# A one-core decoder layer: gate projections and convolution norm ahead of attention, table load inside the expert loop

**Profile.** How to read it: one execution, slowest core, us unless ns; L and a number is a source line. 1 busy time by engine, 2 the same in 40 slices (tenths; PEclk the granted TensorE clock), 3 DMA queues, 4 the chain that set the end, 5 groups by cost and what they waited for, 6 DMA issues and landing times.

```text
span 1907.2 us, 24704 instructions
## 1 busy us (share of the span) xinstructions
PE 1721.4 (90%) x7558; PEld 1356.4 (71%) x7558; DVE 1522.4 (80%) x1668; ACT 1230.0 (64%) x1533; POOL 386.8 (20%) x324
## 2 busy tenths in 40 slices
PE   6991779998599999999999999999999999999977
PEld 5870458853377777777777777777777777777746
DVE  2599852212699999999999999999999999999943
ACT  3442542211278787787878778777877877787752
POOL 2691224400211111111111111111111111111100
PEclk9995779999699999999999999999999999999999
DMA  7220002084299999993999769399999999999821
GB/s 281 102 89 0 1 1 88 18 304 165 81 353 377 373 360 367 377 362 101 371 372 362 257 229 354 104 371 372 360 368 378 358 363 377 371 358 368 295 66 44
DMA packets 133552, 491.12 MB, mean 258 GB/s; under 512 B 6676, under 2 KB 7316, under 8 KB 133462
## 3 DMA queue, kind: packets, MB, share of 16 engines
q1 hardware_dynamic: 121094, 445.02, 61.3%
q0 software_dynamic: 11856, 43.52, 8.6%
q10 hardware_dynamic: 576, 2.23, 0.4%
HBM read 464.54 MB, written 26.21 MB: 257 GB/s over the span
## 4 chain that ended last, share of the span: by engine, by line
DVE 39%; issue 29%; PE 23%; ACT 4%; ACTq 2%; DMA 1%; DVEq 1%; POOL 0%; SPq 0%; POOLq 0%
PE ps L1316 20%; DVE UTr L1243 17%; DVE R1r L1243 7%; DVE X L1260 3%; DVE X L1256 2%; DVE X L1255 2%; ACT R2r L891 2%; PE ps L1548 2%; DVE X L1265 1%; DVE Xr L1249 1%; PE ps L1573 1%; DVE R L1015 1%; ACTq L883 1%; ACTq L882 1%; DVE mx L1032 1%
## 5 line engine op out<-in xcount | busy, mean ns | idle before, releaser
L1243 DVE TENSOR_TENSOR UTr<-ring,R2r 128x1024 fp32r<-128x1024 f32 x560 | 650.9, 1218 | 69.0 <-ACT R2r L891 68.2
L1316 PE MATMUL ps<-R2r,R4r 128*128 128x512 f32 x1960 | 639.6, 396 | 5.7 <-DVE UTr L1243 5.7
L891 ACT ACTIVATE R2r<-ring 128x1024 fp32r<-128x1024 f32 x560 | 565.4, 1052 | 50.8 <-PE ps L1316 50.8
L1316 PE MATMUL ps<-UTr,R4r 128*128 128x512 f32 x1120 | 438.2, 391 | 0.0
L1316 PEld LDWEIGHTS ps<-R2r,R4r 128*128 128x128 f32 x1960 | 366.5, 188 | 91.4 <-DVE Xr L1249 11.2
L1316 PE MATMUL ps<-R1r,R4r 128*128 128x512 f32 x1400 | 386.4, 390 | 0.0
L1243 DVE TENSOR_TENSOR R1r<-ring,R1r 128x1024 fp32r<-128x1024 f32 x280 | 329.6, 1217 | 0.4
L1316 PEld LDWEIGHTS ps<-R1r,R4r 128*128 128x128 f32 x1400 | 262.8, 188 | 55.4
L891 ACT ACTIVATE R1r<-ring 128x1024 fp32r<-128x1024 f32 x280 | 283.1, 1047 | 10.8 <-PE ps L1316 10.7
L1316 PEld LDWEIGHTS ps<-UTr,R4r 128*128 128x128 f32 x1120 | 210.8, 188 | 45.3
L627 POOL CAST sel_c<-sel_tab 128x128 fp32r x35 | 88.3, 2524 | 620.9 <-PE ps L1316 620.9
(11 more groups left out here) (238 smaller groups left out, 1742.8 us busy)
## 6 DMA issues: line engine op xcount, KB each, us to landing
ring<-in_w_gate_up SPq DMA_DIRECT2D x128, 2048.0 KB, 11.2
ring<-in_w_down SPq DMA_DIRECT2D x64, 2048.0 KB, 9.8
ring<-in_w_in SPq DMA_DIRECT2D x9, 2048.0 KB, 9.6
ring<-in_w_o SPq DMA_DIRECT2D x2, 2048.0 KB, 8.5
ring<-in_w_ple_gate SPq DMA_DIRECT2D x2, 2048.0 KB, 13.5
X<-in_x SPq DMA_DIRECT2D x4, 512.0 KB, 6.8
ring<-in_w_attn_out SPq DMA_DIRECT2D x1, 2048.0 KB, 7.7
ring<-in_w_conv_out SPq DMA_DIRECT2D x1, 2048.0 KB, 7.7
```

Source lines behind the costliest of these rows:

```text
L891: nc.scalar.activation(w_hi[p % NB], raw_piece(p), ACT.Copy).then_inc(hi_ready, 1)
L1243: nc.vector.tensor_tensor(w_lo[p % NB], raw_piece(p), w_hi[p % NB].bitcast(F32), ALU.subtract).then_inc(lo_ready, 1)
L1316: return nc.tensor.matmul(o, a, b, start=start, stop=stop, **kw)
```

**Timings so far.**

- time, median of 3 (lowest to highest): 1910.08 us (1908.21 to 1910.47)
- the profiled execution: time, span: 1909.04 us, 1907.2 us
- mean granted clock of TensorE: 0.96
- busy: TensorE, VectorE, ScalarE, GpSimd: 90%, 80%, 64%, 20%
- chain that ended last: VectorE 39%, issue 29%, TensorE 23%, ScalarE 4%
- VectorE's weight subtraction in the loop (L1243 into UTr), idle before it: 69.0 us, of which 68.2 until ScalarE's copy
- table load at L903: 35 times, 1283 ns each

**Task.**

```python
u = rms_norm(h, g_mix)
q, k, v, c_in, gate_a, gate_b = split(u @ w_in)        # 512, 512, 512, 1024, 1024, 1024 columns
a = diff_attention(q, k, v, lam, lam_init, g_subln) @ w_attn_out     # 4 heads, causal
b = conformer_conv(c_in, ...) @ w_conv_out   # GLU, causal depthwise conv of 31 taps, LayerNorm, SiLU
m = sigmoid(gate_a) * a + sigmoid(gate_b) * b
h = h + m @ w_o
h = h + moe(rms_norm(h, g_ffn), ...)         # top 4 of 32 experts, clamped SwiGLU, blocks of 128 rows
h = h + (p @ w_ple) * sigmoid(rms_norm(h, g_ple) @ w_ple_gate)
return rms_norm(h, g_final)
```

**Change tried.** The 16 gate tiles (8 for each gate) are projected on their own: ten between the projections and attention, five in thirds in attention's steps, one behind it. ScalarE copies each into two ring slots (`g_keep`), where four wide Sigmoids are later done in place. The convolution's mean, centring, variance, root, SiLU and split stand among and behind the first ten gate tiles, ahead of attention. GpSimd's last ten taps go with the gate pieces. Branch tiles then run alone, over four pairs of banks. The ring's slots and the order of the loads follow. In the expert loop the dummy Sigmoid moves from the start of the block to a place between the copies of pieces 9 and 10.

```diff
-    slots = [0, 1, 2, 3, 0, 1, 2, 3, 0, 1, 2, 1, 2]
+    slots = [0, 1, 2, 3, 0, 1, 0, 1, 0, 1, 0, 4, 2]
...
+    GA, GZ = 10, 15
...
 sync:
+                if name == "wo0":
+                    sp.wait_ge(gate_mm, NG)
+                if name == "wo1":
+                    sp.wait_ge(m_ready, KD // 2)
...
-            for c in (4, 5, 3, 0, 1, 2):
+            for c in (0, 1, 3, 5, 4, 2):
...
 gpsimd:
-                if n_piece == 19:
-                    for j in LATE_TAPS:
+                if n_piece >= 22:
+                    for j in LATE_TAPS[2 * (n_piece - 22):2 * (n_piece - 22) + 2]:
                         tap(j)
...
 scalar:
+            def keep_gate(g):
+                act.wait_ge(gate_mm, g + 1)
+                q, c = g // 4, g % 4
+                nc.scalar.activation(g_keep[q // 2][:, q % 2, c, :], ps[:, gate_bank(g), :], ACT.Copy)\
+                    .then_inc(gate_out, 1)
+                d_hi_out(22 + g)
+
+            for g in range(GA):
+                keep_gate(g)
+                for j in LATE_TAPS[2 * g:2 * g + 2]:
+                    product(j)
+                if g == GA - 3:
+                    act.wait_ge(conv_c, CT)
+                    for t in range(CT):
+                        nc.scalar.activation(sg[:, t, :], conv[:, t, :], ACT.Square).then_inc(conv_sq, 1)
+            act.wait_ge(conv_var, 1)
+            nc.scalar.activation(ex[:, 0, 0, :], ps[:, 3, :], ACT.Sqrt, ...).then_inc(conv_sd, 1)
+            (conv Sigmoid and conv_hi copies, as they stood behind attention)
...
             for i in range(NI + 3):
...
-                if i < 5:
-                    for j in LATE_TAPS[2 * i:2 * i + 2]:
-                        product(j)
+                if i % 3 == 2 and GA + i // 3 < GZ:
+                    keep_gate(GA + i // 3)
...
+            for g in range(GZ, NG):
+                keep_gate(g)
             (o_hi copies)
+            for half in range(2):
+                for c in range(2):
+                    act.wait_ge(gate_out, 8 * half + 4 * c + 4)
+                    part = g_keep[half][:, c, :, :]
+                    nc.scalar.activation(part, part, ACT.Sigmoid).then_inc(gates_sig, 1)
+            for k in range(2, KD):
+                d_hi_out(20 + NG + k)
...
-                    nc.scalar.activation(gs[:, 1:2], epsc[:, 0:1], ACT.Sigmoid)
                     hi(0, 1, 2, 3, 4, 5)
                     results_out(b)
-                    hi(6, 7, 8, 9, 10, 11, 12, 13)
+                    hi(6, 7, 8, 9)
+                    nc.scalar.activation(gs[:, 1:2], epsc[:, 0:1], ACT.Sigmoid)
+                    hi(10, 11, 12, 13)
                     sig(0)
...
 vector: mean, centring, reciprocal, scaling, SiLU and conv_lo move from behind
 attention's step 8 and its end to directly behind the taps; then
             for k in range(KD):
-                b = 4 * ((k + 1) % 2)
-                dve.wait_ge(gates_sig, 2 * k + 2)
+                b = 2 * (k % 4)
+                dve.wait_ge(gates_sig, 2 * (k // 4) + 2)
                 dve.wait_ge(branch, k + 1)
-                link(nc.vector.tensor_tensor(mT[:, k, :], ex[:, k % 2, 0, :], ps[:, b + 2, :], ALU.mult))
+                ga, gb = (g_keep[k // 4][:, c, k % 4, :] for c in range(2))
+                link(nc.vector.tensor_tensor(mT[:, k, :], ga, ps[:, b, :], ALU.mult))
...
 tensor:
+            def gate_tile(g, steps=range(3)):
+                if steps[0] == 0 and g >= 2:
+                    pe.wait_ge(gate_out, g - 1 if g < GA else g)
+                by_channels(20 + g, gate_bank(g), gate_mm, steps)
+
+            for g in range(GA):
+                gate_tile(g)
+                if g == GA - 4:
+                    pe.wait_ge(conv_tap, TAPS * (CT - 1))
+                    pe.wait_ge(pool_tap, TAPS - 1)
+                    (four matmuls with ones: the mean) .then_inc(conv_mean, 1)
+                if g == GA - 2:
+                    pe.wait_ge(conv_sq, CT)
+                    (four matmuls with ones: the variance) .then_inc(conv_var, 1)
+            pe.wait_ge(gate_out, GA)
...
             for i in range(NI + 3):
                 if i < NI:
                     score(i)
+                if i < 3 * (GZ - GA):
+                    if i == 0:
+                        pe.wait_ge(conv_sd, 1)
+                    gate_tile(GA + i // 3, range(i % 3, i % 3 + 1))
...
+            for g in range(GZ, NG):
+                gate_tile(g)
             (o turns)
             for k in range(KD):
-                if k >= 1:
-                    if k == 1:
-                        pe.wait_ge(o_split, H)
-                    gate_pair(k)
-                b = 4 * ((k + 1) % 2)
+                b = 2 * (k % 4)
+                if k >= 4:
+                    pe.wait_ge(m_ready, k - 3)
```

More of the change, by code:

```diff
@@ L74, in trunk_layer @@
              ("k", cols(w_in_v, 1)), ("v", cols(w_in_v, 2)),
-             ("ga0", cols(w_in_v, 5)), ("gb0", cols(w_in_v, 7)), ("ao", w_ao_v), ("co", w_co_v),
-             ("ga1", cols(w_in_v, 6)), ("gb1", cols(w_in_v, 8)),
+             ("ga0", cols(w_in_v, 5)), ("gb0", cols(w_in_v, 7)),
+             ("ga1", cols(w_in_v, 6)), ("gb1", cols(w_in_v, 8)), ("ao", w_ao_v), ("co", w_co_v),
              ("wo0", cols(w_o_v, 0)), ("wo1", cols(w_o_v, 1))]
     at = {name: i for i, (name, _) in enumerate(dense)}
-    slots = [0, 1, 2, 3, 0, 1, 2, 3, 0, 1, 2, 1, 2]
+    slots = [0, 1, 2, 3, 0, 1, 0, 1, 0, 1, 0, 4, 2]
     uses = [slots.count(s) for s in range(SLOTS)]
@@ L89, in trunk_layer @@
     pieces = [(name, c) for name in ("conv_a", "conv_g", "q", "k", "v") for c in range(4)]
-    for k in range(KD):
-        pieces += [(f"ga{k // 4}", k % 4), (f"gb{k // 4}", k % 4), ("ao co", k)]
+    NG = 2 * KD
+    pieces += [(name, c) for name in ("ga0", "gb0", "ga1", "gb1") for c in range(4)]
+    pieces += [("ao co", k) for k in range(KD)]
+    GA, GZ = 10, 15
     with ExitStack() as ctx:
@@ L125, in trunk_layer @@
         o_tok = X[:, 0:2048].rearrange("p (t d) -> p t d", t=TB)
+        g_keep = [ring[:, s, :].rearrange("p (c k s) -> p c k s", c=2, k=4) for s in (2, 3)]
         o_hi = Xr[:, 2048:4096].rearrange("p (h s) -> p h s", h=H)
@@ L304, in trunk_layer @@
         o_out = sem("o_out")
-        gate_a = sem("gate_a")
-        gates = sem("gates")
+        gate_mm = sem("gate_mm")
+        gate_out = sem("gate_out")
         o_split = sem("o_split")
@@ L392, in tap_batch, with gate_bank @@
             return range(2 * (n - 10) + 1, 2 * (n - 10) + 3)
+        def gate_bank(g):
+            return 4 + g % 2 if g < GA else 3
         LATE_TAPS = range(tap_batch(19)[-1] + 1, TAPS)
@@ L482, in _ @@
                     sp.dma_start(x_sb, x_t).then_inc(x_again, 16)
-            for c in (4, 5, 3, 0, 1, 2):
-                if uses[c]:
+            for c in (0, 1, 3, 5, 4, 2):
+                if uses[c] and c != 3:
                     sp.wait_ge(*used_up[lies_in(c, len(dense))])
                 else:
-                    sp.wait_ge(gates, KD)
+                    sp.wait_ge(m_ready, KD)
                 sp.dma_start(chunk_slot(c), expert_chunk(0, c)).then_inc(ring_in[c], 16)
@@ L687, in d_hi_out @@
                     act.wait_ge(proj, 20)
-                elif n > 21:
-                    act.wait_ge((gate_a, gates, branch)[(n - 22) % 3], (n - 22) // 3 + 1)
+                elif 21 < n < 22 + NG:
+                    act.wait_ge(gate_mm, n - 21)
+                elif n >= 22 + NG:
+                    act.wait_ge(branch, n - 21 - NG)
                 for w, to, k in piece(n):
@@ L745, in _ @@
                     d_hi_out(21)
+            def keep_gate(g):
[13 more added lines that the diff above has]
+            act.wait_ge(conv_var, 1)
+            nc.scalar.activation(ex[:, 0, 0, :], ps[:, 3, :], ACT.Sqrt, bias=epsc[:, 0:1], scale=1.0 / CW)\
+                .then_inc(conv_sd, 1)
+            for t in range(CT):
+                act.wait_ge(conv_n, t + 1)
+                nc.scalar.activation(sg[:, t, :], conv[:, t, :], ACT.Sigmoid,
+                                     bias=cvec[:, t, TAPS + 2:TAPS + 3],
+                                     scale=cvec[:, t, TAPS + 1:TAPS + 2]).then_inc(conv_ready, 1)
+            for t in range(CT):
+                act.wait_ge(conv_out, t + 1)
+                nc.scalar.activation(conv_hi[:, t, :], conv[:, t, :], ACT.Copy).then_inc(conv_hi_ready, 1)
             nc.scalar.activation(lame[:, :], lam2[:, :], ACT.Exp).then_inc(lam_exp, 1)
@@ L809, in _ @@
                 nc.scalar.activation(o_hi[:, h, :], ps[:, h, :], ACT.Copy).then_inc(o_out, 1)
[L810 to L814, removed]
-                b = 4 * ((k + 1) % 2)
[L816 to L821, removed]
-                for c in range(2):
[L823 to L827, removed]
+            for half in range(2):
+                for c in range(2):
+                    act.wait_ge(gate_out, 8 * half + 4 * c + 4)
[3 more added lines that the diff above has]
+                d_hi_out(20 + NG + k)
             act.wait_ge(m_ready, KD)
```

(54 more changed lines are left out.)

**Effect.** The kernel needs nearly the same time, 0.45% more.

| | before | after |
|---|---|---|
| time, median (lowest to highest) | 1910.08 us (1908.21 to 1913.06) | 1918.93 us (1917.74 to 1919.66) |
| ratio after to before, 95% interval | | 1.0045 (1.003 to 1.0059) |
| span of the profiled execution | 1907.2 us | 1917.1 us |
| mixer's products done (end of the stretch of branch tiles) | 397.1 us | 379.8 us |
| table loads in the expert loop | 35 | 70 |

The kernel became 0.45% slower.

What follows compares the result with a forecast made beforehand. Before attention TensorE waits for VectorE's taps; behind the norms and turns, 528 matmuls fill TensorE for 122.75 us. From 1910 us, -22 in the mixer and +6 in the expert loop gave 1894 us, range 1870 to 1914.

Steps and rivals of the forecast that it cites:

- The load at the start is worth almost nothing: Start of each expert block: the 1.5 us saved by moving the table load are spent again waiting at piece 10.
- A single load ahead of piece 10 would cost 0.2 us per block: Expert loop: loading ahead of piece 10 makes VectorE wait there; +0.2 us per block, 35 blocks, +6 us.
- The mixer: Part ahead of the expert loop: -97 us after attention, +66 ahead of it, +9 inside, -22 us in sum.
- end of the taps: Ahead of attention: gate pieces bring GpSimd back while some 50 taps are left; taps end at 198 us, not 177.
- convolution norm, now ahead of attention: Behind the taps: the norm's chain, mean to split, takes some 45 us; attention starts at 243 us instead of 177.
- attention, with five gate tiles in it: Inside attention: five gate tiles add 27 us of TensorE, mostly into its gaps, and the centring leaves; about +9 us.
- norms, turns, gate and branch tiles behind attention: After attention: 336 gate matmuls leave (78 us), about 10 of the convolution norm's 28.7 us stay; saves about 97 us.
- The other side: Taps and norm chain 20 us longer from GpSimd's traffic, table load 0.5 us per block (+17): about 1925 us; slower 0.14.

**Why the prediction was wrong.**

It forecast 1894 us as the sum of -22 us in the mixer and +6 us in the expert loop (0.2 us in 35 blocks, which is 7); 1918.93 us was measured, with -17 us in the mixer and some +25 us in the loop.

**The load at the start is worth almost nothing: right.** The argument was that ScalarE's copies wait for TensorE later in the block, so what is saved at the start is lost there. Without any load in the loop VectorE waited 0.71 instead of 1.98 us at the start, but the kernel took 1907.33 against 1909.45 us (ratio 0.9989, 0.9978 to 1.0001), when 1.3 us in each of 35 blocks would have been 45. The copies of pieces 9 to 13 came every 1.36 us, each released by TensorE.

**A single load ahead of piece 10 would cost 0.2 us per block: right in kind, too small.** A kernel that really had one load per block, at that place, took 1920.75 against 1909.45 us (ratio 1.0053, 1.0035 to 1.0072), 11.3 us or 0.32 us per block. So the place alone was bad, and two loads per block, with 25 us, more than doubled it. Where a second load fell into ScalarE's wait for VectorE, directly ahead of the block's first Sigmoid, the kernel took 1911.7 us, ratio 1.0013 (1.0002 to 1.0023).

**The mixer: right in kind, nearly right in sum, partly by luck.** Forecast -22 us. With the dummy back at its place the kernel took 1893.34 against 1911.9 us (ratio 0.9899, 0.9881 to 0.9917); in the traces the mixer's products were done 17.3 us earlier. By terms:

| stretch | forecast | trace |
|---|---|---|
| end of the taps | +21 | +30 |
| convolution norm, now ahead of attention | +45 | +43.5 |
| attention, with five gate tiles in it | +9 | +1.6 |
| norms, turns, gate and branch tiles behind attention | -97 | -92.3 |

The sum is nearer than its terms, since their errors (+9, -1.5, -7.4, +4.7) partly cancel. The first row was mis-sized: GpSimd was busy nearly all of the time from 152 to 180 us, and VectorE's taps took 2.0 us each instead of 0.65. The prediction named the gate pieces as what keeps GpSimd busy; about 15 of the 28 us were GpSimd's own last taps, which the change had moved in among them. GpSimd's work stretched too: a subtraction took 2.84 us, against 2.39 in the kernel before at 282 us, where VectorE was busy for 3.9 of 10 us. The third was too high; the five gate tiles found TensorE idle, as it had been busy some 14.5 of each 20 us there, and in the new kernel the clock in two 20 us slices of attention (260 to 300 us) was granted in full, where it had been 0.60 to 0.83 in the slices from 180 to 240 before. The fourth fell short, as 13.7 us of the norms and turns stayed and not 10; the last gate tile stands in them.

**The other side.** The prediction's strongest case for a slower kernel had the table load cost 0.5 us per block, and the mixer 20 us more than forecast. The first half came nearer to what happened than the forecast, but from another mechanism: a second load, at 0.72 us per block (25 us in 35).

**What to carry to other kernels.**

A dummy activation that pulls a table load forward also decides how many loads there are: moved behind a plain copy in a loop body, it doubled them here. Look which instruction carries the load in the trace, count the loads, and ask what the first activation of the body gets once the dummy is gone. When time is to be saved on one engine of a ring, look at the next wait on the same engine: here it waited for TensorE at five pieces in a row, about a third of the way into the block, and nearly everything saved ahead of that was lost there.

**What the runs showed of the hardware.**

One GpSimd subtraction of 128x1 elements lasted 27.22 us while VectorE ran tap after tap, 0.19 us without them. The Trainium skill, "SBUF — State Buffer", section "SBUF: two separate sides", says that a VectorE operation with two SBUF inputs and a GpSimd operation that reads SBUF exclude each other for a whole instruction. The trace agrees that one shuts out the other, and shows more: some 41 of VectorE's instructions (27.22 us at 0.66) passed, and GpSimd had its turn only when they ended. With GpSimd's full-size work the two alternated, at 2.0 us per tap instead of 0.65 and 2.84 us per subtraction instead of 2.39.
